# Two of four convolution group norms moved into the in-projection, and 24 more FFN matmuls in the first eight attention steps

### What is the reference?

```python
h = modulate(rmsnorm(x, norm1_g), sh1, sc1)
x = x + 0.5 * g1[:, None, :] * swiglu(h, ffn1_w_gate, ffn1_w_up, ffn1_w_down)
h = modulate(rmsnorm(x, norm2_g), sh2, sc2)
x = x + g2[:, None, :] * hybrid_mixer(h, w_in, forget_bias, conv_w, group_norm_g, w_out)
h = modulate(rmsnorm(x, norm3_g), sh3, sc3)
x = x + 0.5 * g3[:, None, :] * swiglu(h, ffn2_w_gate, ffn2_w_up, ffn2_w_down)
return rmsnorm(x, final_g)
...
def hybrid_mixer(h, w_in, forget_bias, conv_w, group_norm_g, w_out):
    proj = h @ w_in                     # q, k, v, f_logit, gate_b, gate_c, xc
...
    att = forgetting_attention(heads(q), heads(k), heads(v), log_f)   # 8 heads of 64, causal
    cv = gate_b * short_conv(gate_c * xc, conv_w)                     # 512 channels
    y = jnp.concatenate([att, cv], axis=-1).reshape(B, S, N_GROUPS, HEAD_DIM)
    y = rmsnorm(y, group_norm_g.reshape(N_GROUPS, HEAD_DIM))          # norm over each group of 64
    return y.reshape(B, S, MIX_WIDTH) @ w_out
```

### What was edited?

PE, ACT and DVE do the group norms of tiles 0 and 1 in the in-projection: the square of tile cc-2 follows ACT's work on tile cc (cc = 2, 3), the matmul follows PE's last matmul of tile cc, Ln and Exp and the two scalings stand at the end of the in-projection. Their PSUM banks come from the ring of all eight. Tiles 2 and 3 are done in one turn in the attention: squares after step 1, matmuls after step 3, Ln and Exp after step 4. In blocks 1 to 7, 24 of the FFN matmuls that were spread evenly are spread over the first eight steps, on top of an even share of the rest; the total in the attention is as before.

```diff
--- before.py
+++ after.py
@@ -18,6 +18,7 @@
 NSLOT = 5
 NSLOT1 = 8
 TAIL = 60
+HEAD = 24
 REST = 70
 N_CONST = 19
 
@@ -371,7 +372,8 @@
 
             def gn_conv(i, n):
                 pe.wait_ge(a_gcs, 4 * i + n + 1)
-                ps = open_group(("gc", i, n), a_gcl, 4 * i + n + 1, n % 2 if i <= EARLY else 2 * (n % 2))
+                ps = open_group(("gc", i, n), a_gcl, 4 * i + n + 1,
+                                None if n < 2 else n % 2 if i <= EARLY else 2 * (n % 2))
                 mm = e.matmul(ps[:], blk_b[:], sq[n % 2][:], start=True, stop=True)
                 close_group(mm, ("gc", i, n))
 
@@ -428,6 +430,8 @@
                                           start=(kc == 0), stop=(kc == 7))
                         close_group(mm, (what, i, cc))
                         unit_used(wname, (what, i, cc))
+                    if cc >= 2:
+                        gn_conv(i, cc - 2)
 
             def ffn2(i, rings):
 
@@ -527,23 +531,24 @@
                 total = 528 - TAIL if i > 0 else 0
                 if i == NB - 1:
                     total = 528 - TAIL - REST
+
+                def share(s2):
+                    return (total - HEAD) * s2 // (2 * len(steps)) + HEAD * min(s2, 16) // 16 if i > 0 else 0
+
                 qk(0)
                 for s in range(len(steps)):
                     if s + 1 < len(steps) and i > EARLY:
                         qk(s + 1)
-                    fill(total * (2 * s + 1) // (2 * len(steps)), (i, s))
+                    fill(share(2 * s + 1), (i, s))
                     if s + 1 < len(steps) and i <= EARLY:
                         qk(s + 1)
                     pv(s)
-                    fill(total * (2 * s + 2) // (2 * len(steps)), (i, s))
+                    fill(share(2 * s + 2), (i, s))
                     if s >= nkb and s % nkb == 2:
                         gn_att(s // nkb - 1)
-                    if s == 3 or (s == 5 and i > 0):
-                        gn_conv(i, s - 3)
-                        gn_conv(i, s - 2)
-                        if i == 0:
-                            gn_conv(i, 2)
-                            gn_conv(i, 3)
+                    if s == 3:
+                        gn_conv(i, 2)
+                        gn_conv(i, 3)
                 last = len(steps)
                 if i > 0:
                     fill(total + TAIL // 2, (i, last))
@@ -771,6 +776,9 @@
                     act.wait_ge(v_u, m + 1)
                     e.activation(y1[cc % 2][:], ubuf[cc % 2][:, 2:TB + 2], AF.Identity,
                                  scale=vecs[:, 48 + cc:49 + cc]).then_inc(a_y1, 1)
+                    if cc >= 2:
+                        gc_square(i, cc - 2)
+                gc_rstd(i, 0)
 
             def tanh(name):
                 _, i, fc = name
@@ -810,14 +818,10 @@
                         ps = group(("s", i, s, half))
                         e.activation(pt[(2 * s + half) % 6][:, n0:TB], ps[:, n0:TB], AF.Exp, bias=biasT[:, kb, h:h + 1],
                                      scale=0.125).then_inc(a_p, 1)
-                    if s == 2:
-                        gc_square(i, 0)
-                        gc_square(i, 1)
-                    if s == 4:
-                        gc_rstd(i, 0)
+                    if s == 1:
                         gc_square(i, 2)
                         gc_square(i, 3)
-                    if s == (4 if i == 0 else 6):
+                    if s == 4:
                         gc_rstd(i, 2)
                     if s >= nkb and s % nkb == 1:
                         ga_square(i, s // nkb - 1)
@@ -1075,6 +1079,8 @@
                     b = gsrc[cc]
                     dve.wait_ge(a_bsb, m + 1)
                     e.tensor_tensor(b[:], b[:], y[:], ALU.mult).then_inc(v_cv, 1)
+                gc_scale(i, 0)
+                gc_scale(i, 1)
 
             def ffn2_part(key):
                 for name in closed.get(key, ()):
@@ -1130,12 +1136,9 @@
                     if s >= nkb and s % nkb == 0:
                         po_copy(i, s // nkb - 1)
                     ffn2_part((i, s))
-                    if s == 4 or (s == 6 and i > 0):
-                        gc_scale(i, s - 4)
-                        gc_scale(i, s - 3)
-                        if i == 0:
-                            gc_scale(i, 2)
-                            gc_scale(i, 3)
+                    if s == 4:
+                        gc_scale(i, 2)
+                        gc_scale(i, 3)
                     if s >= nkb and s % nkb == 3:
                         ga_scale(i, s // nkb - 1)
                 po_copy(i, 3)
```

### What does the profiler show before the change?

The page is one execution under the profiler, slowest core; times in us unless marked ns, Lnnn a source line. Parts: engine busy times, 40 slices in busy tenths (PEclk is TensorE's granted clock), DMA queues, the critical chain, the costliest instruction groups (busy, mean ns, idle before and its releaser), DMA issues.

```text
span 3193.6 us, 43059 instructions; the slowest of 8 cores (3168.0 to 3193.6 us)
## 1 busy us (share of the span) xinstructions
PE 2910.2 (91%) x13840; PEld 1252.8 (39%) x13840; DVE 1125.0 (35%) x1832; ACT 1540.1 (48%) x2539; POOL 67.5 (2%) x146
## 2 busy tenths in 40 slices
PE   0798989999999988999998998999999999989997
PEld 0343434444444434444443344334334333423343
DVE  1433434533223344344343234225224322521243
ACT  0220313224224354545546656665775677498631
POOL 1000000000000000000000000000000000000000
PEclk9898999999999988999999999999999999999998
DMA  9948677564452253345344335225225322612253
GB/s 209 221 108 201 144 194 163 163 172 113 102 161 78 88 175 104 122 126 185 106 133 156 95 107 177 85 84 203 68 89 167 107 73 65 200 52 68 77 175 112
DMA packets 124533, 417.21 MB, mean 131 GB/s; under 512 B 14688, under 2 KB 20832, under 8 KB 118752
## 3 DMA queue, kind: packets, MB, share of 16 engines
q1 hardware_dynamic: 97344, 306.43, 30.9%
q0 software_dynamic: 13152, 82.86, 12.2%
q10 hardware_dynamic: 13824, 25.17, 2.8%
HBM read 410.75 MB, written 72.37 MB: 151 GB/s over the span
## 4 chain that ended last, share of the span: by engine, by line
PE 81%; ACT 6%; DMA 6%; issue 4%; DVE 2%; SPq 0%; ACTq 0%; DVEq 0%; POOL 0%; POOLq 0%
PE pb L444 17%; PE pb L349 16%; PE pb L367 9%; PE pb L456 9%; PE pb L513 7%; PE pb L491 5%; PE pb L427 5%; PE pb L404 3%; PE pb L564 3%; DMA ada_late<-ada 2%; ACT pt L811 2%; DMA ada_early<-ada 2%; PE pb L392 2%; PE pb L336 2%; DMA hms<-hst 1%
## 5 line engine op out<-in xcount | busy, mean ns | idle before, releaser
L811 ACT ACTIVATE pt<-pb,biasT 128x512 bf16<-128x512 f32 (+3 forms) x1152 | 683.9, 648 | 316.5 <-PE pb L491 200.8
L444 PE MATMUL pb<-hF,wsl 128*128 128x512 bf16 x2816 | 731.4, 382 | 6.5 <-DVE sg L1086 5.5
L444 PEld LDWEIGHTS pb<-hF,wsl 128*128 128x128 bf16 x2816 | 259.3, 98 | 327.0 <-issue 66.6
L675 ACT ACTIVATE sl<-pb 128x512 bf16<-128x512 f32 x176 | 104.6, 594 | 543.7 <-PE pb L349 519.0
L513 PE MATMUL pb<-pt,Vc 128*128 128x512 bf16 (+3 forms) x1152 | 335.7, 369 | 21.0 <-ACT pt L811 13.9
L349 PE MATMUL pb<-hT,W1g 128*128 128x512 bf16 x1408 | 339.6, 384 | 6.1 <-ACT hT L643 5.8
L456 PE MATMUL pb<-actT,wsl 128*128 128x512 bf16 x1408 | 343.7, 379 | 0.3 <-DVE actT L1094 0.3
L367 PE MATMUL pb<-actT,wd 128*128 128x512 bf16 x1408 | 317.8, 387 | 21.6 <-DVE actT L966 21.6
L349 PE MATMUL pb<-hT,W1u 128*128 128x512 bf16 x1408 | 335.7, 382 | 0.0
L1086 DVE SCALAR_TENSOR_TENSOR sg<-th,pb 128x512 bf16<-128x512 f32 x176 | 121.0, 688 | 604.5 <-ACT th L780 541.4
L491 PE MATMUL pb<-qT,KT 64*128 64x512 bf16 (+3 forms) x1152 | 217.1, 373 | 70.1 <-ACT pt L811 26.5
(11 more groups left out here) (126 smaller groups left out, 2146.7 us busy)
## 6 DMA issues: line engine op xcount, KB each, us to landing
wsl<-sin SPq DMA_DIRECT2D x88, 512.0 KB, 4.6
wsl<-s2g SPq DMA_DIRECT2D x88, 512.0 KB, 3.8
wsl<-s2u SPq DMA_DIRECT2D x88, 512.0 KB, 3.7
ada_late<-ada ACTq DMA_DIRECT2D x96, 256.0 KB, 6.3
wsl<-s2d SPq DMA_DIRECT2D x64, 384.0 KB, 3.1
wd<-s1d SPq DMA_DIRECT2D x56, 384.0 KB, 17.0
wsl<-s2d SPq DMA_DIRECT2D x64, 320.0 KB, 3.0
wd<-s1d SPq DMA_DIRECT2D x56, 320.0 KB, 3.9
```

What stands on the lines that cost most here:

```text
L444: mm = e.matmul(ps[:], wv[:, kc, (fc % 2) * 128:(fc % 2 + 1) * 128], hF[:, kc, :], start=(kc == 0), stop=(kc == 7))
L811: e.activation(pt[(2 * s + half) % 6][:, n0:TB], ps[:, n0:TB], AF.Exp, bias=biasT[:, kb, h:h + 1], scale=0.125).then_inc(a_p, 1)
```

### What were the times without the change?

| what | value |
|---|---|
| device time, median of 3 runs | 3218.33 us (3218.33, 3201.65, 3547.54) |
| profiled execution, its own time | 3195.11 us |
| span of its slowest core | 3193.6 us (cores 3168.0 to 3193.6) |
| mean granted TensorE clock of that core | 0.976 |
| PE busy | 2910.2 us, 91% |
| ACT busy | 1540.1 us, 48% |
| DVE busy | 1125.0 us, 35% |
| chain that ended last | PE 81%, ACT 6%, DMA 6%, issue 4%, DVE 2% |

### What happened to the run time?

The kernel now needs 0.72% more time.

The changed kernel takes 1.0072 times the kernel before (95% interval 1.0042 to 1.0103): that is about 23 us more, where 8 us less were forecast. The medians of all runs are 3227.31 us and 3207.07 us; they hold also the runs of either kernel in which the cores of a die were granted a lower clock, and the ratio does not. The mean span of the eight cores in the two profiled executions rises from 3184.9 to 3208.7 us.

A forecast was written before the change was run, and what follows sets the result against it. ACT was taken to limit the attention's start, PE nearly full elsewhere; about 5 us back against 4.2 lost per block 1 to 7, up to 4 lost in block 0, plus a little clock gain, gave 3202 us against 3210, range 3172 to 3232.

The forecast's parts named there:

- The price in the in-projection: In-projection, where PE is full: two moved group-norm matmuls wait behind ACT's work, about 2.1 us new idle each.
- a little from fewer dips of the clock: Start of the attention: fewer clock dips (0.95 in block 3's stretch) add an unsized little to a near-zero sum.
- The return: Start of each attention, where ACT is the limit and PE idles: 4 to 6 us a block recovered.
- The table loads: Start of attention: one ACT table load before the logarithms, 1.28 us, and one back, taken as equally long, go.
- the matmuls brought forward: Start of attention: 24 FFN matmuls at 0.23 us bring 5.5 us of work into PE's idle time.
- The strongest way to the other side: Late first Exp holds PE up, nothing recovered, stalls cost 8 blocks 8 us each: 3280 us; over 2% slower 0.04.
- The sum: Blocks 1 to 7: about 5 us back, 4.2 lost each; block 0 up to 4 lost; near zero.

### Why was the prediction wrong?

**The main cause.** The change costs time because two small matmuls per block were put into a full TensorE stage ahead of the ACT work that they depend on. PE takes its matmuls in order, so it idles 16 times for 33.1 us in all, and behind the second idle time the clock is granted at half rate (1.2 GHz): 42.7 us at half rate in the first eight steps of the attention (here called its start) of blocks 1 to 7, against 15.0 before. In-projection and attention of these seven blocks take 1716.3 us in the mean of the cores, 22.3 more than before. Putting the first of the two matmuls where its input was long ready took 22.0 us off; filling both waits with useless matmuls, which leaves the order as it is and only keeps PE running, took 16.5 us off, and that is the clock alone; doing the first and filling only the second took 32.6 us off, more than the change had added. (The 22.0 and the 16.5 share a few us, since the first wait alone had brought most of the 9.0 us at half rate in the in-projection.)

**The price in the in-projection: right.** Forecast were about 2.1 us of idle time for each of the two matmuls, from the copy, the scaling and the square ahead of it. Measured were 2.06 and 2.07 us in block 2.

**The clock: the step that failed.** The prediction counted on "a little from fewer dips of the clock", with the start of the attention fuller. The little was most of the forecast: 0.8 us a block from the other terms, less up to 4 in block 0, leaves 1.6 us, so some 6 of the 8 us had to come from the clock. The stretch did get fuller, and the clock got worse: from 15.0 to 42.7 us at half rate. The idle time was looked at as a sum over the stretch, when the new 2.07 us stand right ahead of it. With both waits filled with useless matmuls the starts idled 31.0 us, more than the changed kernel's 27.8, and had 13.7 us at half rate. The price of the half rate, by that run, is 16.5 us; the term should have stood in the sum as a loss.

The Trainium skill (TensorE: Matmul & The Clock Gate, "A second HAM failure mode: psum-queue depth-cycling") tells of a kernel that cycles through PSUM banks, in which frequent small idle times between groups of matmuls make the clock swing between its two levels. The trace shows such swings too (51 falls of the clock in 56 block starts), but behind single waits of about 2 us for ACT.

**The return: mis-sized.** Forecast were about 5 us a block back, from two table loads less on ACT, moved squares, Ln and Exp, and 24 matmuls to fill with. If the in-projection's idle time (28 us more) and the clock (16.5 us) are taken as the whole price in blocks 1 to 7, the rise of 22.3 us leaves 22 us of return, 3.2 us a block. That is a remainder and not a measurement, but another run agrees: with the first matmul later and the second wait filled, these blocks took 10.3 us less than before while 7 x 2.11 us of useless matmuls stood in them, some 25 us together, of which up to 5 can be the clock. Two parts of the forecast were short. The table loads: ACT executes 114 of them on each core before and 104 after, 10 fewer where two a block would be 14 over blocks 1 to 7 (two fewer in blocks 1 to 5, none in blocks 6 and 7, where one load already served both turns of Ln before); the load itself is 1.28 us, as read. And the matmuls brought forward: alone they made these blocks 8.9 us longer, and on top of the moved norms they gave 3.1 us, hardly more than the cores differ. PE then waits for a PSUM bank that DVE frees behind ACT's Tanh (23.0 us of such waits with the matmuls alone, 5.5 before, 11.4 with the change), and with the matmuls alone the half-rate time in the starts also rose, from 15.0 to 29.2 us; how much of the 8.9 us is due to each was not separated. In this stretch, where ACT is the limit, work for PE that soon needs ACT's answer was no filler.

The Trainium skill (ScalarE: Activation LUTs, "Table sets: the hidden batching unit") has Exp with Tanh in one set, and Ln with Exp in another. The trace of the changed kernel agrees: the norm's turn of Ln inside the in-projection shows no load (1496.55 us in block 2, the first load after it at 1503.31 ahead of the Tanh), and its turn inside the attention has one before it and one before the next Tanh.

**The strongest way to the other side.** The prediction named a way in which the late first Exp of the attention gives all of the return away, at 8 us a block, and gave it little chance. The first Exp was late, but with the first matmul alone put right and the first Exp left where it was, the blocks were back at 1694.3 us, the sum of the kernel before (1694.0). The late Exp limits what can be had by placing the second matmul later: with both matmuls later the kernel took 1.0031 (0.9984 to 1.0079) of the time before, and the wait came back in the attention.

**The sum.** Per block the prediction had 4.2 us lost, 5 us back and a little from the clock. The runs showed 4.0 lost (28/7), 3.2 back and 2.4 lost to the clock (16.5/7): 3.2 us a block, 22 us in seven blocks. Block 0, forecast to lose up to 4 us, lost 1.7, since its attention got shorter. Of the 31 us between forecast and measurement the clock makes up some 23 (6 expected as a gain, 16.5 lost) and the return some 13; the in-projection and block 0 came out 1 to 2 us better each.

### What carries over to other kernels?

On an engine that works in order, an instruction's place has to follow the latency of what it depends on: moved up into a full stage, a 0.38 us matmul cost 2.06 us of idle time each time, and moved some 16 matmuls later, behind work that is ready, the first of the two cost no wait that the stages show. The second had no such place: put into the attention, its wait came back there. Read the granted clock of the stretch behind every new wait, not only the wait. And before filling an idle stretch, ask which engine frees the filler's buffers; if it is the one that limits the stretch, as ACT was here, the filler waits too.

### What did the runs show of the hardware?

The half rate went with where the idle time stood more than with how much of it there was: 45.8 us idle in the starts came with 15.0 us at half rate before the change, 27.8 us with 42.7 after it, and 31.0 us with 13.7 when the waits just ahead were filled. The amount is not without effect or not separated from it: with the 24 matmuls alone, 55.1 us idle came with 29.2 us at half rate.

One wait of 2.07 us at the end of the in-projection brought it: without the first wait, the half rate in the starts was still 42.6 us. And it moved with the wait: with both matmuls later, and the second one's wait behind the first score, the half rate began 3.2 to 6.9 us behind that score, where with the change it had begun between 0.1 us ahead of it and 2.2 us behind it.

Extra matmuls whose results are thrown away took 16.5 us off seven blocks. They stood in waits of PE that were there anyway (2.11 us of matmuls in waits of 2.06 us); no run has more of them than fit.
